# Fewer row buffers in the last expert stage, and the expert weights laid out by VectorE instead of ScalarE

### Which function is being tuned?

```
def blk(xb):                                   # xb: 128 tokens x 1024
    q = (xb @ wq).reshape(n, PEER_HEADS, 2, PEER_DK // 2)
    s = jnp.einsum('nhpd,hpkd->nhpk', q, keys)
    ...                                        # top 16 of 8 heads -> 128 experts per token
    act = gelu(jnp.einsum('nkd,nd->nk', u[eidx], xb)) * g
    return jnp.einsum('nk,nkd->nd', act, v[eidx])
```

### Which lines change?

Three edits that belong together.

1. **Row buffers.** s1 gets 8 buffers like s0; the buffers at the arena's start are gone.
2. **Turning and strips go from ACT to DVE.** DVE's 32x32 block transpose turns indices and weights, one instruction per quarter in place of 16 ACT copies. The strip is no longer a scaled unit matrix made anew for each row group. Two strips of 4 x 64 columns are cleared once; for each quad DVE writes one 4x4 block per partition (columns 28 to 31), the turned weights masked by a block pattern, and PE reads a 32-column window whose place (28 - 4i) depends on the quad. The turned order is another one than before, so the sums come out with their partitions permuted.
3. **Sums put back in order.** After the last quad of a tile ACT copies the PSUM sums to SBUF (two copies, 128x512), PE multiplies them with a permuted unit matrix (eight products of the shape of L2143), and only then `residual` runs; it moves from step quad + 2 to quad + 5, and END grows by 4 steps.

```diff
-ROWBUF = {("p", 0): 6, ("s", 0): 8, ("p", 1): 6, ("s", 1): 16}
+ROWBUF = {"p": 6, "s": 8}
...
-            rowbuf = [arena[:, BUF + D * b:BUF + D * (b + 1)] if b < OWN else area(D * (b - OWN), D) for b in range(NB)]
+            rowbuf = [arena[:, BUF + D * b:BUF + D * (b + 1)] for b in range(NB)]
...
+                for q in range(h0 // 2, (h0 + nh) // 2):
+                    cols = slice(32 * q, 32 * q + 32)
+                    nc.vector.transpose(row_noT[t][:, cols], row_no[t][:, cols]).then_inc(sem("no_T"), 1)
...
-                    dve.wait_ge(sem("v_used"), at("v_used", 32 * (t + 1)))
+                    dve.wait_ge(sem("sum_in"), at("sum_in", t + 1))
...
+                    if v == 40:
+                        for b in range(2):
+                            nc.vector.memset(strip[b], 0.0).then_inc(sem("strip_clear"), 1)
                     for t in range(nt):
-                        if v == quad_at(t, 31) + 2:
+                        for q in range(4):
+                            if v == start_at(t, q) - 3:
+                                cols = slice(32 * q, 32 * q + 32)
+                                dve.wait_ge(sem("row_w"), at("row_w", 8 * t + 2 * q + 2))
+                                link(nc.vector.transpose(row_wT[t][:, cols], row_dot[t][:, cols]))
+                        for n in range(32):
+                            if v == quad_at(t, n) - 3:
+                                if 32 * t + n >= 2:
+                                    dve.wait_ge(sem("v_used"), at("v_used", 32 * t + n - 1))
+                                else:
+                                    dve.wait_ge(sem("strip_clear"), 2 * (nth_of(tag, l) + 1))
+                                q, i = divmod(n, 8)
+                                w = row_wT[t][:, 32 * q:32 * q + 32].rearrange("p (c i) -> p c i", c=4)[:, :, i:i + 1]
+                                nc.vector.tensor_tensor(strip[n % 2][:, :, 28:32], w.to_broadcast([P, 4, 4]),
+                                                        K("block").rearrange("p (o g) -> p o g", o=1).to_broadcast([P, 4, 4]),
+                                                        ALU.mult).then_inc(sem("strip"), 1)
+                        if v == quad_at(t, 31) + 5:
                             residual(t)
...
-                            if v == start_at(t, q) - 4:
-                                act.wait_ge(sem("row_w"), at("row_w", 8 * t + 2 * q + 2))
-                                quarter_turned(row_wT[t], row_dot[t], q).then_inc(sem("w_T"), 1)
...
-                                for g in range(4):
-                                    ins = nc.scalar.activation(strip[n % 2][:, g, :], K("eye"), ACT.Copy,
-                                                               scale=row_wT[t][:, 32 * q + 8 * g + i:32 * q + 8 * g + i + 1])
-                                ins.then_inc(sem("strip"), 1)
+                        if v == quad_at(t, 31) + 1:
+                            act.wait_ge(sem("v_used"), at("v_used", 32 * (t + 1)))
+                            if tag == "p":
+                                act.wait_ge(sem("u_used"), at("u_used", NROW))
+                            if t:
+                                act.wait_ge(sem("peer_res"), at("peer_res", 2 * t))
+                            for c in range(2):
+                                nc.scalar.activation(sums[c], row_acc[c][:, :], ACT.Copy).then_inc(sem("sum_out"), 1)
...
-                                                               strip[n % 2][:, g, :],
+                                                               strip[n % 2][:, g, 28 - 4 * i:60 - 4 * i],
...
+                        if v == quad_at(t, 31) + 3:
+                            pe.wait_ge(sem("sum_out"), at("sum_out", 2 * t + 2))
+                            for c in range(2):
+                                for g in range(4):
+                                    ins = nc.tensor.matmul(row_acc[c][32 * g:32 * g + 32, :], unmix[:, g, :], sums[c],
+                                                           start=True, stop=True, tile_position=(0, 32 * g))
+                            ins.then_inc(sem("sum_in"), 1)
```

More of the change, by code:

```diff
@@ L157, in per_mix @@
     n.update({"chosen": units, "final_tops": units, "final_exp": units, "u_used": rows, "v_used": rows // 4, "strip": rows // 4,
-              "row_gelu": rows // GROUP, "row_w": rows // GROUP, "no_T": 4 * nt, "w_T": 4 * nt,
+              "row_gelu": rows // GROUP, "row_w": rows // GROUP, "no_T": 4 * nt, "sum_out": 2 * nt, "sum_in": nt,
               "peer_res": 2 * nt, "lnf_in": 32, "x_done": nt})
@@ L1804, in experts @@
             STRIP = base + 5 * P * nt
-            strip = [area(STRIP + P * b, P, r="p (g x) -> p g x", g=4) for b in range(2)]
-            BUF = STRIP + 256
-            rowbuf = [arena[:, BUF + D * b:BUF + D * (b + 1)] if b < OWN else area(D * (b - OWN), D) for b in range(NB)]
+            strip = [area(STRIP + 256 * b, 256, r="p (g x) -> p g x", g=4) for b in range(2)]
+            BUF = STRIP + 512
+            rowbuf = [arena[:, BUF + D * b:BUF + D * (b + 1)] for b in range(NB)]
             def tile_cols(v, t):
@@ L1818, in experts @@
             else:
-                TOPS = BUF + OWN * D
+                TOPS = BUF + NB * D
                 CAND, EQ, TOP = TOPS + 1024, TOPS + 1568, TOPS + 3616
-                assert TOP + 768 <= 28416
+                assert TOP + 768 <= 28672
             res_tmp = [(rowbuf[0] if tag == "p" else area(EQ, D))[:, 512 * c:512 * (c + 1)] for c in range(2)]
+            sums = [(rowbuf[1] if tag == "p" else area(EQ + D, D))[:, 512 * c:512 * (c + 1)] for c in range(2)]
+            unmix = ident.rearrange("p (i g) -> p g i", g=4)
             row_max = row_small[:, 4:8]
@@ L1972, in token @@
                 return 32 * q + 8 * (n % 4) + n // 4
-            END = quad_at(nt - 1, 31) + 4
+            END = quad_at(nt - 1, 31) + 8
             FETCH = sorted([(P * t + k, 0, t, k) for t in range(nt) for k in range(P)] +
@@ L1977, in experts @@
             FETCH_NO = {f[1:]: i for i, f in enumerate(FETCH)}
-            def fetched_into(b):
-                return sum(len(range(b, 2 * P * TILES[m[0]], ROWBUF[m])) for m in MIXES[:nth_of(tag, l)] if b < ROWBUF[m])
             def row_here(eng, which, t, k):
                 i = FETCH_NO[which, t, k]
-                eng.wait_ge(sem(f"row_in{i % NB}"), 16 * (fetched_into(i % NB) + i // NB + 1))
+                per = [len(range(b, 2 * NROW, NB)) for b in range(NB)]
+                eng.wait_ge(sem(f"row_in_{tag}{i % NB}"), 16 * (per[i % NB] * l + i // NB + 1))
                 return rowbuf[i % NB]
@@ L2084, in act_rows @@
             def act_rows(act):
-                def quarter_turned(dst, src, q):
-                    cols = slice(32 * q, 32 * q + 32)
-                    for g in range(4):
-                        for j in range(4):
-                            ins = nc.scalar.activation(dst[32 * j:32 * j + 32, 32 * q + 8 * g:32 * q + 8 * g + 8],
-                                                       src[32 * g:32 * g + 32, cols].rearrange("p (m j) -> p j m", j=4)[:, j, :],
-                                                       ACT.Copy)
-                    return ins
                 for v in range(END):
@@ L2098, in act_rows @@
                             nc.scalar.activation(final(x), final(x), ACT.Exp).then_inc(sem("final_exp"), 1)
-                            act.wait_ge(sem("chosen"), at("chosen", x + 1))
-                            t, h0, nh = units[x]
-                            for q in range(h0 // 2, (h0 + nh) // 2):
-                                quarter_turned(row_noT[t], row_no[t], q).then_inc(sem("no_T"), 1)
                     if v >= GROUP + 2 and v % GROUP == 2 and v // GROUP - 1 < NROW // GROUP:
```

20 lines of the change are left out of this document (4 added, 16 removed).

### What does the profiler show before the change?

The page is one execution under the profiler, slowest core; times in us unless marked ns, Lnnn a source line. Parts: engine busy times, 40 slices in busy tenths (PEclk is TensorE's granted clock), DMA queues, the critical chain, the costliest instruction groups (busy, mean ns, idle before and its releaser), DMA issues.

```text
span 4077.2 us, 54139 instructions
## 1 busy us (share of the span) xinstructions
PE 2805.8 (69%) x21455; PEld 1661.4 (41%) x21455; DVE 2118.2 (52%) x5284; ACT 861.9 (21%) x2760; POOL 1768.5 (43%) x1738
## 2 busy tenths in 40 slices
PE   5869488767898456665676765886788952555556
PEld 1868465446675132221533334653566630001011
DVE  4362475575513785545743227656552269744541
ACT  0231222332111122113221111314122022221111
POOL 1000333434431345666555424243443236777775
PEclk7979698779999668877888877896899975777688
DMA  9506666656685789998689967575567657999997
GB/s 331 198 14 216 152 224 230 240 169 208 213 293 181 289 302 320 348 341 316 242 301 357 357 229 200 209 276 185 189 207 255 241 199 270 360 392 409 391 409 309
DMA packets 346477, 1077.51 MB, mean 264 GB/s; under 512 B 30466, under 2 KB 34696, under 8 KB 346096
## 3 DMA queue, kind: packets, MB, share of 16 engines
q0 software_dynamic: 231168, 829.37, 57.4%
q1 hardware_dynamic: 115056, 244.67, 16.7%
HBM read 1070.25 MB, written 3.67 MB: 263 GB/s over the span
## 4 chain that ended last, share of the span: by engine, by line
PE 32%; DMA 23%; DVE 19%; POOL 15%; issue 7%; ACT 4%; DVEq 0%; SPq 0%; ACTq 0%; POOLq 0%
DMA arena<-in_peer_v,arena 16%; POOL arena L2014 14%; PE ps L2143 9%; PE ps L579 4%; DVE arena L2066 4%; PE ps L1562 3%; DMA arena<-in_peer_u,arena 2%; PE ps L1575 2%; PE ps L1588 2%; DMA ring<-in_w_in 2%; DMA ring<-in_w_mod 2%; PE ps L1671 1%; ACT arena L2090 1%; PE ps L1252 1%; DVE arena L1856 1%
## 5 line engine op out<-in xcount | busy, mean ns | idle before, releaser
L2143 PE MATMUL ps<-arena 128*32 128x512 f32 x3072 | 984.2, 753 | 701.6 <-DMA arena<-in_peer_v,arena 562.8
L2066 DVE CUSTOM_DVE_ANT_1 arena<-arena,hT 128x1024 f32<-128x1024 f32 x768 | 929.3, 1224 | 658.1 <-DMA arena<-in_peer_u,arena 646.0
L2014 POOL DMA_INDIRECT arena<-in_peer_u,arena x768 | 824.5, 1074 | 895.3 <-DVE arena L2066 547.4
L2014 POOL DMA_INDIRECT arena<-in_peer_v,arena x768 | 822.7, 1071 | 777.4 <-PE ps L2143 422.5
L2143 PEld LDWEIGHTS ps<-arena 128*32 128x32 f32 x3072 | 163.7, 124 | 1424.4 <-issue 695.6
L579 PE MATMUL ps<-hT,ring 128*128 128x256 f32 (+1 forms) x2496 | 464.5, 346 | 94.5 <-DVE arena L603 81.5
L579 PEld LDWEIGHTS ps<-hT,ring 128*128 128x128 f32 x2496 | 400.0, 202 | 174.5 <-DVE arena L603 85.1
L2122 ACT ACTIVATE arena<-const,arena 128x32 f32<-128x32 f32 x768 | 181.8, 310 | 518.2 <-PE ps L2143 504.8
L1562 PE MATMUL ps<-hT,ring 128*128 128x128 f32 (+1 forms) x1536 | 261.5, 330 | 4.3 <-DMA ring<-in_w_in 3.7
L1562 PEld LDWEIGHTS ps<-hT,ring 128*128 128x128 f32 x1536 | 233.4, 192 | 47.9 <-issue 23.7
L2090 ACT ACTIVATE arena<-arena 32x8 f32<-32x8 f32 (+1 forms) x768 | 163.2, 213 | 204.8 <-DVE arena L2030 150.4
(11 more groups left out here) (335 smaller groups left out, 3752.7 us busy)
## 6 DMA issues: line engine op xcount, KB each, us to landing
ring<-in_w_in SPq DMA_DIRECT2D x60, 2048.0 KB, 12.3
ring<-in_w_mod SPq DMA_DIRECT2D x24, 2048.0 KB, 10.1
ring<-in_w_br SPq DMA_DIRECT2D x12, 2048.0 KB, 9.6
ring<-in_w_out SPq DMA_DIRECT2D x8, 2048.0 KB, 8.2
ring<-in_peer_wq SPq DMA_DIRECT2D x8, 2048.0 KB, 9.2
arena<-in_peer_u,arena POOLq DMA_INDIRECT x768, 6.6
arena<-in_peer_v,arena POOLq DMA_INDIRECT x768, 6.7
ring<-in_w_in SPq DMA_DIRECT2D x4, 1536.0 KB, 12.1
```

The source lines that it names most:

```text
L2014: pool.indirect_dma_start(rowbuf[i % NB], None, v_rows if which else u_rows, bass.IndirectOffsetOnAxis(ap=offset, axis=0))\
L2066: nc.vector.tensor_tensor_reduce(row, row, tile_cols(hT, t), 1.0, 0.0, ALU.mult, ALU.add, row_dot[t][:, k:k + 1]).then_inc(sem("u_used"), 1)
L2143: ins = nc.tensor.matmul(row_acc[c][32 * g:32 * g + 32, :], strip[n % 2][:, g, :], rows[g][:, 512 * c:512 * (c + 1)], start=(n == 0), stop ...
```

### How long did it take before?

| | before |
|---|---|
| time, median of 3 runs (lowest to highest) | 4087.82 us (4078.97 to 4094.37) |
| the profiled execution: its own time, its span | 4078.97 us, 4077.2 us |
| granted PE clock, mean share | 0.825 |
| busy PE, DVE, ACT, POOL | 2805.8, 2118.2, 861.9, 1768.5 us |
| share of the chain that ended last: PE, DMA, DVE, POOL, issue, ACT | 32%, 23%, 19%, 15%, 7%, 4% |
| gathers of u, of v | 768 and 768, 829.37 MB together |
| first gather of the experts p0, s0, p1, s1 | 480.5, 1360.1, 2482.0, 3328.4 us |

### What happened to the run time?

The kernel now needs 3.4% more time.

| | before | after |
|---|---|---|
| time, median (lowest to highest) | 4083.39 us (4070.88 to 4094.37, 4 runs) | 4221.30 us (4205.41 to 4237.29, 4 runs) |
| ratio, 95% interval | | 1.0339 [1.0288, 1.0390] |
| profiled execution: time, span, mean clock | 4078.97, 4077.2 us, 0.825 | 4229.06, 4227.3 us, 0.829 |

What follows compares the result with a forecast made beforehand. The prediction took the tail to be bound by the DMA engines. From the profiled 4079 us it added 105 (edit 1), 20 (edit 3) and 8 - 12 (edit 2) for 4200, typically 4205 us, 2.9% slower; range 4140 to 4255.

Steps and rivals of the forecast that it cites:

- closed loop: Tail with 8 buffers: next quad's first v gather waits for PE to finish this quad; 12.6 to 13.0 us a quad.
- The tail runs at the rate of the DMA engines: Tail before the change: eight 512 KB gathers at 410 GB/s take 10.2 us, so DMA sets the quad's pace.
- upper bound of 143: Edit 1 in the tail: cost if quads take 13.8 and then 13.4 us, against 105 us forecast.
- the zero for the first 43 steps and the seam: Tail's first 43 steps and seam between tiles: held by DVE work in both kernels, so edit 1 costs 0 there.
- the loop's size: Tail quads with 8 buffers: 13.0 us for the first, then 12.6, and 6.19 with v alone.
- PE's time in order at five tiles: Edit 3 on all tiles but the last: PE's added work ahead of mixer products, 3 us each, 15 us.
- -4 us forecast (8 - 12): Edit 2: DVE's added strips and transposes cost 8 us, relieving ACT gives back 12 us.
- Rival A: Tail: 8 buffers still keep DMA busy, gathers land in 4.4 us, loop 10.3 us, total 4085 us; chance 0.10.
- estimate of 9.1 us for the loop: Tail loop by the Trainium skill's rule of 3.2 us per 512 KB gather; it would make 8 buffers enough.
- Rival B: PE waits for DVE's late strips at 40 quads beside selection, some 50 us more, total 4255 us; chance 0.12.
- worry about DVE's wait for `v_used`: Edit 2: free with 6 or 8 buffers, but with 16 a true wait with all later dots queued behind it.
- The signs: Expected trace: tail v gathers 12.0 to 13.4 us apart, DMA share 0.8 to 0.85, some 330 GB/s, ACT about 524 us.

Runs made afterwards that it cites:

- b8r: Kernel before with 8 tail buffers, PE doing both products row by row and releasing each v row's buffer by itself: 4034.66 us, 0.9869.
- b8o: Kernel before with 8 tail buffers and PE's products row by row, but a quad's four buffers released together: 4191.36 us, 1.0261.
- b8: Kernel before with one number changed, 8 row buffers instead of 16 in the tail: 4224.53 us, 1.0341.
- a16: Changed kernel with 16 row buffers in the tail again, so edits 2 and 3 alone: 4086.98 us, 1.0008.

### Why was the prediction right, and where it was not?

**The sign, the size and the place** were right: the tail now waits in the closed loop, +127 us in the tail's table rows from the first gather to quad 1.31, and b8r shows the loop by cutting it, with b8o beside it to show that the order of the products alone doesn't cut it (854.4 us of tail against 860.0 and 756.0).

**What held the tail before was read wrong.** "The tail runs at the rate of the DMA engines" took a share of 1.03 for the limit. The limit was POOL's issuing: no issue waited for a buffer, and their lengths give every spacing, also the 11.66 us beside the selection, where the DMA engines had a share of 0.96 at 355 GB/s. The price of edit 1 came out in spite of it, since it was taken from the spacings themselves (10.38, 10.23), and because both limits lie at some 10 us for eight gathers; that is luck.

**Edit 1, mis-sized: 105 us forecast, 139 +- 11 measured alone**, near the upper bound of 143. The tail of b8 against before is +10.3 (to the end of quad 0.0), +65.7 (quads 0.0 to 0.31, forecast 53), +4.9 (seam between tiles), +54.4 (quads 1.0 to 1.31, forecast 52), and +4.3 behind the last quad. Of the 34 us that were missing, 15 are the step that failed, the zero for the first 43 steps and the seam; 15 are the loop's size and 4 the end. With 16 buffers the first v gathers are in SBUF when the weights come, and PE waits for ACT's strip (the row at 3424.08 above). With 8 the gathers run only eight ahead of DVE's dots; PE waits for the gather with the strip long ready, as in the chain of any later quad:

```profile
3440.20 0.96 ACT L2122 ACTIVATE arena<-const,arena 128x32 f32<-128x32 f32 x4
3441.10 1.61 POOL L2014 DMA_INDIRECT arena<-in_peer_v,arena  x1 [0.30 <-issue]
...
3446.79 1.89 PE L2143 MATMUL ps<-arena 128*32 128x512 f32 x2 [101.07 <-DMA arena<-in_peer_v,arena]
```

The loop's own size in b8 was 13.2 us (quads 0.1 to 0.16), 13.0 (to 0.31) and 12.7 (1.1 to 1.18) against 13.0, 12.6 and 12.6 taken, and with v alone 6.39 against 6.19. The 4.3 us at the very end come after the last issue of output, which is at the same distance from the last quad in both; they stand in each kernel with 8 buffers in the tail (28.0 to 28.2, or 31.2 with edit 3) and in none with 16. Their cause wasn't sought.

**Edit 3: 20 us forecast, and the cost fell elsewhere.** Three seams gave 17.8 us and the last tile 3.1 (1.08 of ACT, 1.96 of PE) of a forecast 5.5: together 20.9. But the forecast priced PE's time in order at five tiles, 3 us each. The runs show that the seam between the tiles of a stage loses nothing of the kind (30.5 us against 30.8 without edit 3), that the eight products take 1.95 us and not 3.1, and that the last seam alone costs 10.5 because the residual stands behind mixer work for as many steps as the code moved it. The sum came out by luck of the parts.

**Edit 2: -4 us forecast (8 - 12), some -20 to -30 measured.** DVE's side cost nothing that can be seen (L2087 172 ns each, as taken), and ACT's relief, to which 12 us were credited, is not the reason as far as the idle copies can tell: the work came back and the time did not.

**Rival A** fell: in the tail of the changed kernel and of b8 a quad takes 12.7 us or more on the mean of each stretch, but for those of v alone. Gathers of v did land sooner, 6.0 us on the median against 6.7, and 5.8 in the chain of the changed kernel against 6.42, but not 4.4. The estimate of 9.1 us for the loop, worked out from the Trainium skill ("SBUF — State Buffer", DMA setup-cost knee) with 3.2 us for 512 KB, falls with it: the shortest single turn was 11.8 us (changed kernel, 4009.43 to 4021.22), and the gather in the turn of b8 shown above took 6.38. **Rival B** fell: PE's idle time ended by a strip of DVE was 17.9 us in all. The prediction's worry about DVE's wait for `v_used` with 16 buffers didn't come true either: a16's tail keeps the spacings of before.

**The signs** came as forecast in most: v gathers 12.8 to 13.2 us apart, 330 GB/s, the stages beside mixers within 2 us together, ACT busy 535 us (524 forecast) and DVE 2143 (2160), first gather of s1 at 3343.9 (within 20 of 3328, though b8 gave 3345.3 without any edit ahead of it, so this sign could tell nothing). The DMA share was forecast at 0.8 to 0.85 and was 0.92: it had been scaled from 1.03 by the bytes, while the earlier trace rows had 0.87 for 306 GB/s, which gives 0.94 for 330. A busy DMA engine isn't one that moves bytes at full rate.

### What carries over to other kernels?

With in-order issue and a ring, too little depth costs what its closed loop costs: add issue, landing, use and hand-back along the chain and compare with the pace of whatever holds the stage without the loop. To find that, don't stop at a busy DMA share; see whether the issuing engine ever waits. Before buying depth, release each buffer as soon as its own user is done. In the tail alone doubling the ring was still worth more (135 us against 104), but the release, with the order of products that goes with it, needs no memory and works in every stage: 190 us in all with 8 buffers in the tail, 33 of them by the order alone, and some 90 with 16. Price a step that moves later by what stands behind it on its engine and what was put between, not by its own duration.

### What was not expected of the hardware?

POOL's issue of a gather is 0.94 us alone and up to 2.04 beside DVE's work, and one that starts inside a dot ends 0.81 us behind it. So eight issues take 9.9 to 11.7 us, and where the ring doesn't hold it back POOL is the limit of the tail, with the DMA engines at a share of 1.0 beside it. The eight products of a quad in the order of rows, with the same number of instructions, gave 33 us with 8 buffers, most of it beside the mixers and with a higher granted clock (0.84 against 0.82); why is open.
